# Up and pool items emptied by ScalarE and GpSimd, pool input weights loaded at the projection stage's end, pool sums in four pieces with the z items

## The diff under test

- The four weight blocks of the pool inputs are loaded at the end of the projection stage into the even buffer. Forty parts of own items (32 of pool inputs, 8 of z) are dealt ahead of the mixing stage's first step (`FIRST_SHARE`), and the parts of the first slot are spread by other weights (`OPENING`). The first slot still ends after 50 parts and the second after 100.
- The first gate group comes ahead of the glu group, and the groups change buffers.
- Items of kind `up0`, `up2` and `pool` are copied out of PSUM by ScalarE into one of three SBUF buffers. GpSimd multiplies and adds them, where VectorE did that straight from PSUM. `up1` stays with VectorE.
- The pool sums come in four pieces, after z items 2, 3, 4 and 6 counted from the first of that group.
- In `ORDER` the third `turn` and the `X` products of level 1 stand ahead of `tanh` and `key`; the next raw columns are loaded at the last third of `mu`.
- In `tw` the eight products go head by head, and the odd heads write to the other half of the PSUM partitions (`side`).

```diff
@@ -682,6 +682,9 @@
                 next_block(len(blocks) - 1)
+                for m in range(WB):
+                    sp.wait_ge(r_mm, m + 1)
+                    sp.dma_start(e.own_w0[:, :].rearrange("p (m f) -> p m f", m=WB)[:, m], io["w_in"][B_PLX + m].rearrange("p k n -> p (k n)")).then_inc(e.pool_w_loaded[m], 16)
                 for r in range(R):
...
@@ -1006,7 +1009,7 @@
 WR = 2
-GROUPS = [("in", B_RW), ("in", B_PLX), ("in", B_S5Z), ("glu", 0), ("in", B_GATE), ("in", B_GATE + 4), ("up", 0),
+GROUPS = [("in", B_RW), ("in", B_PLX), ("in", B_S5Z), ("in", B_GATE), ("glu", 0), ("in", B_GATE + 4), ("up", 0),
           ("in", B_PLZ), ("in", B_GATE + 16), ("in", B_GATE + 20), ("up", 2), ("in", B_RWZ), ("in", B_GATE + 8),
...
@@ -1056,8 +1059,8 @@
     ("shift",), ("w", 0), ("ba",), ("ka",), ("br",), ("clump",), ("turn", 0), ("tw", 0), ("turn", 1),
-    ("s", 0), ("mu", 0), ("X", 0, 0), ("mu", 1), ("X", 0, 1), ("XT", 0, 0), ("XT", 0, 1), ("o",), ("tanh",),
-    ("key",), ("turn", 2), ("X", 1, 0), ("X", 1, 1), ("mu", 2), ("y",), ("sq",), ("XT", 1, 0), ("lora",),
+    ("s", 0), ("mu", 0), ("X", 0, 0), ("mu", 1), ("X", 0, 1), ("XT", 0, 0), ("XT", 0, 1), ("o",),
+    ("turn", 2), ("X", 1, 0), ("X", 1, 1), ("mu", 2), ("tanh",), ("key",), ("y",), ("sq",), ("XT", 1, 0), ("lora",),
     ("w", 1), ("XT", 1, 1), ("X", 2, 0), ("X", 2, 1), ("scan",), ("XT", 2, 0), ("XT", 2, 1), ("tw", 1),
...
@@ -1095,12 +1098,16 @@
 
-START_SHARE = 50
-FIRST_SHARE = 0
+OPENING = {'lora': 7, 'ssq': 7, 'rn': 1}
+START_SHARES = {-2: 50, -1: 50}
+FIRST_SHARE = 40
 
...
 
+SIDE_KINDS = ("up0", "up2", "pool")
+SUMS_AT = [FIRST_OF[2] + n for n in (2, 3, 4, 6)]
+
 SAMPLE_SHARE = 20
...
@@ -1110,14 +1117,19 @@
     parts = [(n, part) for n in range(len(ITEMS) - N_TAIL) for part in range(parts_of(n))]
-    plan, done, first = [], 0, 0
+    plan, done, first, waiting = [], 0, 0, []
 
...
             plan.append(("own", n, part))
-            if part == parts_of(n) - 1 and n + 1 == FIRST_OF[4]:
-                plan.append(("pool_sums",))
+            if part == parts_of(n) - 1:
+                if ITEMS[n][0] in SIDE_KINDS:
+                    waiting.append(n)
+                    if len(waiting) > 2:
+                        plan.append(("side", waiting.pop(0)))
+                if n in SUMS_AT:
+                    plan.append(("pool_sums", SUMS_AT.index(n)))
         done = max(done, until)
...
@@ -1127,18 +1139,21 @@
         if i < 0:
-            share = START_SHARE
+            share = START_SHARES[i]
         elif i >= N - 1:
...
         else:
-            share = (len(parts) - 2 * START_SHARE - CLUMP * (N - 1) - SAMPLE_SHARE - LAST_SHARE) * count(steps) / rest
-        total, so_far = max(count(steps), 1), 0
+            share = (len(parts) - sum(START_SHARES.values()) - CLUMP * (N - 1) - SAMPLE_SHARE - LAST_SHARE) * count(steps) / rest
+        weights = OPENING if i == -2 else PRODUCTS
+        total, so_far = max(sum(weights.get(s[0], 0) for s in steps), 1), 0
         for s in steps:
...
                 plan.append(s)
-            so_far += PRODUCTS.get(s[0], 0)
+                if s[0] in ("shift", "key", "feat", "ba"):
+                    plan.extend(("side", waiting.pop(0)) for _ in range(len(waiting)))
+            so_far += weights.get(s[0], 0)
             due = min(round(first + share * so_far / total), len(parts))
...
@@ -1146,6 +1161,7 @@
     deal(len(parts))
+    plan.extend(("side", n) for n in waiting)
     return plan
...
@@ -1223,7 +1240,7 @@
             "s1_mm", "s_sb", "s_zero", "s0_loaded", "o0_mm", "o0_sb", "o_mm", "bonus_mm", "cen", "gsq", "gvar", "groot", "on", "on_mm", "y_out",
-            "y5_loaded", "gelu", "in5", "y5_done", "small_loaded", "pool_sums", "pool_done", "rw_done", "own_mm", "merged",
+            "y5_loaded", "gelu", "side_used", "in5", "y5_done", "small_loaded", "pool_sums", "pool_done", "rw_done", "own_mm", "merged",
             "x_loaded", "proj_mm", "proj_act", "proj_dve", "out_mm", "out_sq", "out_s1", "out_root", "out_rs", "out_normed", "out_summed", "stored")}
...
@@ -1245,6 +1262,10 @@
 
+        def side(c, par):
+
+            return c if par == 0 else 1 - c
+
         def rows_in(j):
...
@@ -1264,6 +1285,12 @@
             eng.wait_ge(own_free[n % REGIONS], n // REGIONS + 1)
+
+        sides = [n for n, x in enumerate(ITEMS) if x[0] in ("up0", "up2", "pool")]
+        gate_items = {(f"up{(GROUPS[g][1] - B_GATE) // KT}", at): n for n, (kind, g, m, at) in enumerate(ITEMS) if kind == "gate"}
+
+        def side_used(eng, n):
+            eng.wait_ge(ev["side_used"], sides.index(n) + 1)
 
...
@@ -1297,7 +1324,7 @@
                     kind, at = GROUPS[g]
-                    dst, done = wg[g % WR], w_loaded[g % WR]
+                    dst, done = wg[(g - 1) % WR], w_loaded[(g - 1) % WR]
                     if g == len(GROUPS) - 1:
...
@@ -1322,12 +1349,11 @@
                 load_raw(0)
-                load_group(1)
+                load_group(2)
                 sp.dma_start(us[:, :, 0:BUF], io["state_pool"]).then_inc(ev["small_loaded"], 16)
...
                 sp.dma_start(y5raw[:, :, :, :], e.y5_scr).then_inc(ev["y5_loaded"], 16)
-                load_group(2)
                 sp.dma_start(s_smp, io["state_rwkv"]).then_inc(ev["s0_loaded"], 16)
...
@@ -1335,12 +1361,12 @@
                 for step in PLAN:
-                    if step[0] == "shift" and 2 <= step[1] + 1 < N:
+                    if step[0] == "mu" and step[2] == 2 and 2 <= step[1] + 1 < N:
                         load_raw(step[1] + 1)
...
                         group += 1
-                    if step[0] == "pool_sums":
+                    if step == ("pool_sums", WB - 1):
                         sp.wait_ge(ev["pool_sums"], 1)
...
@@ -1426,14 +1452,15 @@
 
-                def pool_sums():
-
-                    pool.wait_ge(ev["small_loaded"], 16 * 3)
-                    for b in range(WB):
-                        evacuated(pool, ITEM_AT["pool_in", b])
-                    ch.after(pool.tensor_copy(us[:, :, BUF:BUF + NS], ux[:, :, EXT - NS:EXT]))
-                    ch.wait()
-                    for g in range(WB):
+                def pool_sums(g):
+
+                    if g == 0:
+                        pool.wait_ge(ev["small_loaded"], 16 * 3)
+                        for b in range(WB):
+                            evacuated(pool, ITEM_AT["pool_in", b])
+                        ch.after(pool.tensor_copy(us[:, :, BUF:BUF + NS], ux[:, :, EXT - NS:EXT]))
+                        ch.wait()
+                    for g in (g,):
                         src, ssrc = ux[:, g, BEFORE - BUF:BEFORE + OWN_P], us[:, g]
...
@@ -1449,7 +1476,30 @@
                         ch.wait()
-                    pool.sem_inc(ev["pool_sums"], 1)
+                    if g == WB - 1:
+                        pool.sem_inc(ev["pool_sums"], 1)
+
+                def own(n):
+                    kind, g, m, at = ITEMS[n]
+                    u = side_out[sides.index(n) % 3]
+                    evacuated(pool, n)
+                    if kind == "pool":
+                        scale = VAT["pool_scale"][0] + at
+                        evacuated(pool, n - 4)
+                        ch.after(tt(u, u, v[:, scale:scale + 1].to_broadcast((P, OWN)), ALU.mult))
+                        ch.wait()
+                        tt(y_pool[:, at, :], u, z[:, at, :], ALU.mult).then_inc(ev["side_used"], 1)
+                        side_used(pool, n)
+                        pool.sem_inc(ev["pool_done"], 1)
+                        return
+                    evacuated(pool, gate_items[kind, at])
+                    if kind == "up0":
+                        tt(acc[:, at, :], u, gate[:, at, :], ALU.mult).then_inc(ev["side_used"], 1)
+                    else:
+                        ch.after(tt(u, u, gate[:, at, :], ALU.mult))
+                        ch.wait()
+                        side_used(pool, ITEM_AT["up0", at])
+                        tt(acc[:, at, :], acc[:, at, :], u, ALU.add).then_inc(ev["side_used"], 1)
 
...
@@ -1472,10 +1524,16 @@
                     kind, g, m, at = ITEMS[n]
-                    if kind.startswith("up") or kind == "pool":
+                    if kind == "up1":
                         return
...
                     done = own_free[n % REGIONS]
+                    if n in sides:
+                        s = sides.index(n)
+                        if s >= 3:
+                            act.wait_ge(ev["side_used"], s - 2)
+                        copy(side_out[s % 3], region(n)).then_inc(done, 1)
+                        return
                     if kind == "pool_in":
...
@@ -1488,7 +1546,7 @@
                         if before:
-                            evacuated(act, ITEM_AT[order_of_up[before - 1], at])
+                            side_used(act, ITEM_AT[order_of_up[before - 1], at])
                         act.activation(gate[:, at, :], region(n), ACT.Sigmoid).then_inc(done, 1)
...
@@ -1567,7 +1625,7 @@
```

(58 more changed lines are left out.)

## The program it belongs to

```python
h = rmsnorm(x, g_pre)
s5_x, s5_z, rw_p, rw_z, pl_x, pl_z, gate_cols = jnp.split(h @ w_in, IN_SPLITS, axis=-1)
y_s5, n_re, n_im = s5_mix(s5_x, ...)
y_rw, n_shift, n_s = rwkv_mix(rw_p, ...)      # chunked: per 64 rows an inverse T of a triangular matrix, and a state
y_pl, n_buf = pool_mix(pl_x, ...)             # window means over 2, 4, 8, 16 rows, then a 128x128 product a group
u_s5 = (y_s5 * jax.nn.silu(s5_z)) @ w_up_s5
u_rw = (y_rw * jax.nn.silu(rw_z)) @ w_up_rwkv
u_pl = (y_pl * jax.nn.silu(pl_z)) @ w_up_pool
gates = jax.nn.sigmoid(gate_cols.astype(jnp.float32)).reshape(bt, t, N_BRANCH, D_MODEL)
merged = gates[:, :, 0] * u_s5 + gates[:, :, 1] * u_rw + gates[:, :, 2] * u_pl
out = merged.astype(x.dtype) @ w_o
return x + rmsnorm(out, g_post), n_re, n_im, n_s, n_shift, n_buf
```

## Baseline

| what | before |
|---|---|
| median of 3 runs (lowest, highest) | 700.59 us (698.55, 703.13) |
| the profiled execution: time, span of its slowest core | 699.25 us, 697.5 us |
| spans of the 8 cores | 671.0 to 697.5 us |
| busy: TensorE / weight loads / VectorE / ScalarE / GpSimd | 87% / 81% / 60% / 36% / 40% |
| mean granted TensorE clock, core 4 | 0.925 |
| chain that ended last: TensorE / VectorE / ScalarE / DMA | 40% / 11% / 6% / 3% |
| VectorE, gating an up item 128x136 (L1678, `gated`) | 16 times, 292 ns each |
| GpSimd, one 128x128 subtraction (L1449) | 4 times, 456 ns each |

### Profiler output for the unedited kernel

How to read it: one execution, slowest core, us unless ns; L and a number is a source line. 1 busy time by engine, 2 the same in 40 slices (tenths; PEclk the granted TensorE clock), 3 DMA queues, 4 the chain that set the end, 5 groups by cost and what they waited for, 6 DMA issues and landing times.

```text
span 697.5 us, 18358 instructions; the slowest of 8 cores (671.0 to 697.5 us)
## 1 busy us (share of the span) xinstructions
PE 609.8 (87%) x7726; PEld 561.7 (81%) x7726; DVE 415.1 (60%) x966; ACT 248.2 (36%) x537; POOL 277.0 (40%) x377
## 2 busy tenths in 40 slices
PE   2799998999999965779999989899999799898794
PEld 2789997998898955768888878788888688787693
DVE  3938897558695002755676745757678946523323
ACT  5813131122222114453454428163636037212202
POOL 6712599989850002564333333315252713000000
PEclk9999999699999996998999979999999979778698
DMA  8823333144423259656222104040403020303332
GB/s 261 171 76 129 115 62 81 26 86 83 94 58 68 48 167 283 152 177 107 66 94 91 69 1 158 2 156 3 157 2 127 15 109 3 123 1 122 122 103 96
DMA packets 60722, 67.33 MB, mean 97 GB/s; under 512 B 30856, under 2 KB 45064, under 8 KB 60640
## 3 DMA queue, kind: packets, MB, share of 16 engines
q1 hardware_dynamic: 55968, 65.85, 33.4%
q10 hardware_dynamic: 4672, 0.31, 0.5%
HBM read 56.61 MB, written 8.13 MB: 93 GB/s over the span
## 4 chain that ended last, share of the span: by engine, by line
PE 40%; DVE 11%; ACT 6%; DMA 3%; issue 2%; POOL 0%; DVEq 0%; SPq 0%; ACTq 0%
PE bank L1986 14%; PE bank L1980 10%; PE bank L1976 3%; PE bank L2076 3%; PE bank L2209 2%; DMA own_w_even<-in_w_in 2%; PE bank L2052 2%; PE bank L2162 1%; PE bank L2146 1%; DVE pm L1698 1%; PE bank L1994 1%; PE bank L2068 1%; DMA raw<-projected 1%; ACT L1539 1%; PE bank L2155 1%
## 5 line engine op out<-in xcount | busy, mean ns | idle before, releaser
L341 PE MATMUL proj_ps<-h_hi,w_high 128*128 128x384 f32 (+1 forms) x312 | 106.6, 342 | 0.8 <-PEq L195 0.8
L343 PE MATMUL proj_ps<-h_hi,w_low 128*128 128x384 f32 (+1 forms) x312 | 102.9, 330 | 0.0
L342 PE MATMUL proj_ps<-h_lo,w_high 128*128 128x384 f32 (+1 forms) x312 | 102.9, 330 | 0.0
L1427 POOL TENSOR_TENSOR ab_levels<-ab_t,level_masks 128x512 f32<-128x512 f32 x33 | 48.1, 1485 | 64.7 <-DVE ab_t L1778 64.7
L1980 PE MATMUL bank<-h_ext,own_w_odd 128*128 128x136 f32 (+1 forms) x384 | 60.8, 305 | 2.4 <-DVE gated L1678 2.4
L341 PEld LDWEIGHTS proj_ps<-h_hi,w_high 128*128 128x128 f32 x312 | 61.3, 196 | 1.2 <-ACT proj_out L223 1.1
L342 PEld LDWEIGHTS proj_ps<-h_lo,w_high 128*128 128x128 f32 x312 | 61.5, 197 | 0.0
L1815 DVE TENSOR_TENSOR t_t<-t_t,bank 128x256 f32<-128x256 f32 (+1 forms) x84 | 33.6, 407 | 46.7 <-PE bank L1986 46.2
L343 PEld LDWEIGHTS proj_ps<-h_hi,w_low 128*128 128x128 f32 x312 | 61.3, 197 | 0.0
L1986 PE MATMUL bank<-t_t,x_m 64*64 64x64 f32 x1312 | 56.3, 229 | 2.8 <-ACT x_m L1471 2.4
L1986 PE MATMUL bank<-t_m,ab_levels 64*64 64x64 f32 x1312 | 56.6, 230 | 1.6 <-DVE ak_t L1799 1.1
(11 more groups left out here) (344 smaller groups left out, 1334.7 us busy)
## 6 DMA issues: line engine op xcount, KB each, us to landing
own_w_odd<-in_w_in SPq DMA_DIRECT2D x5, 2048.0 KB, 10.0
own_w_even<-in_w_in SPq DMA_DIRECT2D x4, 2048.0 KB, 10.6
w_raw<-in_w_in SPq DMA_DIRECT2D x13, 512.0 KB, 4.8
own_w_even<-in_w_up SPq DMA_DIRECT2D x3, 2048.0 KB, 11.0
projected<-proj_out SPq DMA_DIRECT2D x9, 516.5 KB, 5.6
raw<-projected SPq DMA_DIRECT2D x8, 580.5 KB, 5.4
xt<-in_x_window SPq DMA_DIRECT2D x8, 512.0 KB, 9.0
s_u_chunks<-proj_out SPq DMA_DIRECT2D x4, 516.0 KB, 3.3
```

What stands on the lines that cost most here:

```text
L341: pe.matmul(out, whi, xhi, start=first, stop=False)
L342: pe.matmul(out, whi, xlo, start=False, stop=False)
L343: return pe.matmul(out, wlo, xhi, start=False, stop=last)
L1427: tt(abm[n], ab, e.lv[:, n:n + 1, :].to_broadcast((P, H, C)), ALU.mult).then_inc(ev["abm"], 1)
```

## A guess before measuring

The mixing stage was taken as bound first by a serial chain while the first tile is prepared, then by TensorE. Savings of 3.6 + 4.8 + 5 = 13.4, rounded to 14, gave 686.5 us, range 677 to 697.

## Measured

Run time went down by 3.0%.

| | before | after |
|---|---|---|
| median (lowest, highest) | 700.4 us (698.6, 703.1) | 679.7 us (676.5, 681.2) |
| ratio, 95% interval | | 0.9697 (0.9637 to 0.9757) |
| the profiled execution: time, slowest core's span | 699.3, 697.5 us | 678.2, 676.4 us |
| spans of the 8 cores | 671.0 to 697.5 us | 661.5 to 676.4 us |

The change saves 3.0%, 21 us. The page of the kernel after, for its slowest core (core 7): span, busy time by engine, and the granted clock in 40 slices.

The account below looks back on a forecast made before the run.

Parts of the forecast that it names:

- the term set to zero: Up items taken from VectorE, 60% busy over the span: counted as saving nothing.
- The three terms: Savings in the mixing stage: 3.6 us at its opening, 4.8 for gate weights, 5 for `tw` products; sum 13.4.
- the step from there to 14: Rounding of the 13.4 us sum up to 14, with the weight waits that go.
- Opening: Mixing stage's start: 5.1 us of pool input products leave the chain, lora starts 1.5 later; about 3.6 saved.
- The fear that the parts would run at the low clock: Slower case: 40 early parts at 0.50 clock take 24 us, lora 12 us later; with GpSimd's multiplies, 709 us.
- Gate weights: Second wait, an 11.7 us load issued after the z items: starting it earlier saves 3.3 us and 1 to 2 of clock.
- The `tw` products: Inverse times w, 17 times: alternating array halves saves some 0.5 us each, 8 us in all, 5 counted because of waits.
- GpSimd's cost: Slower case: roughly 32 new multiplies, 0.45 us each, hold up ScalarE's copies and regions; with slow early parts, 709 us.

## Looking back

### Why the prediction was right, and what it missed

The forecast was 686.5 us with a range of 677 to 697; measured were 679.7 us against 700.4, a ratio of 0.9697 (0.9637 to 0.9757). The direction held. The sum fell 6.8 us short, and the step that failed is the term set to zero, the up and pool items: put back alone, it cost 7.4 us. Two other terms came out near their size for reasons that hold only in part. The three terms add up to 13.4; the step from there to 14 was not worked out.

There is no single main cause. (A tile here is the stretch from the inverse of the tile before it to its own, as a median of eight cores.) Over the eight cores, in the mixing stage of the profiled executions, TensorE waited 48.9 us a core before and 41.9 after, its `tw` products took 20.9 and 11.8 us, and it spent 68.5 and 49.5 us at the 1.2 GHz level. Four parts are of like size, as each put back alone shows: the up and pool items emptied by ScalarE instead of VectorE (7.4 us), the 40 early parts (5.8), the new placement of the `tw` products (5.9) and the gate weights ahead of glu's (5.7). They add up to 24.8 beside a gain of 21.3 (0.0303 of 702). Each of those ratios has an interval of 1.0 to 1.4% to either side, and the stretches of the profiles that hold the changed work bear out the first and the second better than the third and the fourth.

- **Opening, 3.6 us forecast.** I said that the pool input products leave the chain (5.1 us) and that the 40 parts, filling TensorE's idle time, would put off the lora products by 1.5 us. Measured: the stretch from the mixing stage's start to the first inverse is 4.0 us shorter (32.8 to 28.8), and lora starts 1.3 us later (10.9 to 12.2 us after the start, medians). The sizes are right, the reason for the 1.3 is not. The 40 parts end at 11.1 us and hold up nothing. With no early parts but the early weights lora still starts at 12.5 us: the first subtraction of raw columns comes later, 5.7 to 5.9 us after the start without the early load of the pool weights and 7.1 to 7.5 in the six kernels that have it. That the raw columns are slower because they are loaded beside the last of these weights fits this and was not tested by itself. The fear that the parts would run at the low clock did not come true; on the slowest core TensorE kept a granted clock of 1.00 from 250 to 270 us, and fell to 0.83 in the stretches from 270 to 300.
- **Gate weights, 4.8 us forecast.** I said that the new order of the groups would take away the wait of 3.3 us and 1 to 2 us of low clock. The stretch from tile 0's inverse to tile 1's is 4.9 us shorter, and the wait for these weights is gone, 4.1 us a core before. But it does not need the new order: with the groups in their old order it is 0.3 us a core, and with all four parts put back nothing. It left with something that those two kernels keep: the early load of the pool weights, the moved steps or the moved loads of raw columns, which were not told apart. The old order costs in another way. With it the kernel took 5.7 us more; in its profile tile 1 is 2.0 us longer and tile 2 4.6, and TensorE stops there for up to 4.7 us within a run of products. So the size was right and the reason was not, which is luck in part.
- **The `tw` products, 5 us forecast.** I said that their time would fall by 0.5 us each and that some would come back as waits. At a granted clock of 1.00 they fall by 0.46 us each. In the steady tiles 2 to 7 that is 5.3 us less, of which 1.0 us was left in the length of the tiles; TensorE's waits grew by 3.0 us there, for ScalarE's copies and VectorE's features. In time the placement gave 5.9 us in the changed kernel, and 7.0 (3.0 to 11.1) alone in the kernel before, ratio 0.9900 (0.9842 to 0.9957). The stretch that holds these products, from tile 1's inverse to up1, shows less: 2.0 us by the median of the cores in the changed kernel, 0.3 by the median and 3.0 by the mean in the kernel before. The forecast agrees with the timed numbers; where the larger part of them lies was not found, and the intervals allow half of it or less. The Trainium skill's page TensorEngine Tiling (Array Packing), section Key Properties, says that different tiles of the array can load weights and multiply in parallel. The trace agrees: eight products that alternate between two halves take 0.64 us, and in one half they took 1.09.
- **Up and pool items, nothing forecast.** This is the step that failed. The argument was that VectorE is 60% busy, an average over stages. In tile 4 the trace of before has TensorE waiting 3.0 us for VectorE to empty one up0 region, and in tile 5 1.5 us at the pool items, both with low clock behind them: 10.2 us at the 1.2 GHz level in those two tiles, 1.9 after. On cores where the clock held, tile 4 took 38.5 us before and 35.9 after; the median before was 41.3, so the low clock cost about as much as the wait. Tiles 4 and 5 are 6.6 us shorter, and with VectorE emptying the regions again both are back (41.4 and 37.8 us).
- **GpSimd's cost.** I named it as the way to a slower kernel, as time that holds up ScalarE. It came in another form and smaller: 1.7 us in tile 3. There GpSimd's subtraction of raw columns waits behind the gating of an up0 item, overlaps VectorE's feature chain, and a copy of 8 columns takes 2.07 us instead of 0.17. The Trainium skill's page SBUF — State Buffer, section SBUF: two separate sides, says that GpSimd and VectorE, when the latter is in a two-port mode or reads two SBUF tensors, share one pair of ports under an exclusive lock held for a whole instruction, and that the loser blocks. The trace agrees: the copy ends with GpSimd's instruction (383.86 and 383.83 us).

Left open: how much of the clock's part is chance. On cores 0 to 3 alone the mixing stage is 15.5 us shorter instead of 20.4. From tile 8's inverse to up1 the kernels have the same products and within 0.4 us the same waits of TensorE, and yet this stretch took 54.3 to 60.9 us (means of eight cores) as the time at the 1.2 GHz level went from 6.7 to 24.4. Tile 8's 2.4 us were not assigned: none of the four parts put back alone brought them back (39.4 to 42.3 us, beside 44.2 before and 41.8 after), all four together did (44.2).

### What to carry to other kernels

Read an engine's share by tile, not over the span: one 3 us wait for an engine that is 60% busy went with a tile 2.7 us longer where the clock held, and 4.1 at the median, as the clock fell behind it. Where idle time waits at a stage's start, put the weights of independent work into the stage before, so that the work can stand in it. When products get cheaper on an engine that is busy nine tenths of the time, list its waits before counting the saving: here 1.0 of 5.3 us was left in the steady tiles. When a part is put back to learn what it was worth, look whether the wait it was meant to remove comes back too: here one did not.

### What the runs showed of the hardware that was not expected

- An 8-column copy on VectorE took 2.07 us in tile 3 on all eight cores of four kernels in which GpSimd gates items (the changed one, and it with the `tw` placement, the early parts or the order of the groups put back), and 0.17 us in that tile on all eight cores of the kernel before and of the one with VectorE emptying the regions. The kernel before shows the same in tile 0 on two cores: on core 4 a copy took 2.07 us beside the 2.23 us subtraction and stands in the chain with 2.00 us; in the changed kernel no copy of tile 0 does.
- With gate weights loaded late, TensorE stopped for 1.4 to 4.7 us in the middle of a run of products on six of eight cores. On core 2 the trace has 16 KB instruction loads at 307.7 and then 320.6 us there, just ahead of the restart at 322.8, but at 304.0, 312.5 and 320.8 in the changed kernel. Stops of over 1 us for which the profile names no cause stand 34 times between 260 and 620 us in the profiles of the six kernels with the early load of the pool weights, and never in the other two; before 33 of the 34 restarts the last 16 KB instruction load began 2.2 to 3.7 us earlier. This fits a late load of instructions behind weight traffic; it was not tested.
- The granted clock was not only 1.00 or 0.50. In seven of the eight profiles it was 0.81 in stretches of 1 to 31 us, on neighbouring cores at the same time (in the changed kernel on cores 4 and 5, from 621 to 662 us). One 128x136 product took 279 ns at 1.00, 313 at 0.81 and 434 at 0.50 (medians).
